# Turning the triangular inverse by 32x32 blocks on VectorE instead of on TensorE, and another order in the first feed-forward step

### What is the reference?

```python
# second block, the mixer whose scan is rewritten by chunks of 64 rows
def rwkv7_scan(r, decay, k, v, kk, a):
    def step(state, inp):
        r_t, w_t, k_t, v_t, kk_t, a_t = inp
        sa = jnp.einsum('bhvk,bhk->bhv', state, -kk_t)
        state = (state * w_t[:, :, None, :]
                 + sa[..., None] * (kk_t * a_t)[:, :, None, :]
                 + v_t[..., None] * k_t[:, :, None, :])
        y_t = jnp.einsum('bhvk,bhk->bhv', state, r_t)
        return state, y_t
...
# second block, the feed-forward and the embedding
        up = causal_dwconv(u @ w_up[i], conv_w[i], conv_b[i])
        gate, val = jnp.split(up, 2, axis=-1)
        f = (jax.nn.gelu(gate, approximate=True) * val) @ w_down[i]
        h = h + rms_norm_2(f, post_ffn_norm[i])
        e = p[i] @ w_ple[i]
        h = h + rms_norm_2(jax.nn.sigmoid(h @ w_ple_gate[i]) * e, ple_norm[i])
```

### What was edited?

- The transposes on TensorE and VectorE's copies of their results are gone. VectorE turns `yy` by 32x32 blocks straight into `xx`, for each part as soon as it is updated. Before the last level the inverse has only its 32x32 diagonal blocks, so turning these in place is the whole turn.
- Products that need the turned inverse on the other half of the partitions read `crossed`, a new tile that ScalarE fills with two copies of 64 partitions in each part. The layout of the products in PSUM changes with it.
- The kept products are spread otherwise: 14 and 9 tiles around the second grams (11 and 9 before), 2 or 3 tiles after a level's second products (3 before).
- VectorE's kept takes and the split of one weight slot move to other places in the levels.
- First step of the feed-forward: GpSimd zeroes the 2 border columns and starts the load of the embedding before it zeroes `y`; ScalarE and VectorE treat the embedding after the convolution's work.

```diff
--- before.py
+++ after.py
@@ -1447,48 +1447,37 @@
             m = pe.matmul(ps[at_[par], 4 + u // 8, 64 * (u % 8):64 * (u % 8) + 64],
                           t["ar"][at_[p], j, x, 0:64], t["bt"][at_[p], par, 4 * jj + x, :], start=True, stop=True)
         m.then_inc(S("grams"), 1)
-        kept_products(c, pe, 11)
+        kept_products(c, pe, 14)
         pe.wait_ge(S("grams_taken"), 3 * b + 1)
         grams(t["kt"], 2)
+        kept_products(c, pe, 9)
 
         def four(p):
 
             for x, q, jj in product(range(CHUNKS), range(2), range(2)):
-                yield q, jj, unit(jj, x, p), 8 * p + 2 * x + q, 8 * p + 4 * q + x, cuts[x]
-
-        def turn_y(p, bank):
-            for x in range(CHUNKS):
-                u = unit(0, x, p)
-                m = pe.transpose(ps[:, bank + p, 128 * x:128 * x + 128], t["yy_flat"][:, 64 * u:64 * u + 128], c.const("ident"))
-            m.then_inc(S("turn_done"), 1)
-
-        pe.wait_ge(S("grams_taken"), 3 * b + 2)
-        for p in range(2):
-            turn_y(p, 0)
-        kept_products(c, pe, 9)
-
+                yield q, jj, unit(jj, x, p), 8 * p + 4 * jj + x, at_[q ^ jj], t["crossed"][at_[1 - q], 4 * p + x, :] if jj else t["xx"][at_[q], unit(0, x, p), :], cuts[x]
+
+        pe.wait_ge(S("grams_taken"), 3 * b + 3)
         for level in range(1, 6):
             v = 2 * (5 * b + level - 1)
             pe.wait_ge(S("masked_ready"), 5 * b + level)
-            if level == 1:
-                pe.wait_ge(S("grams_taken"), 3 * b + 3)
-                pe.wait_ge(S("turn_ready"), v + 2)
             for p in range(2):
                 if level > 1:
                     pe.wait_ge(S("inverse_ready"), v - 2 + p + 1)
-                for q, jj, u, ux, ut, cut in four(p):
-                    m = pe.matmul(ps[at_[jj], 2 * p + q, cut], t["lm"][at_[q], u, :], t["yy"][at_[q], u, :], start=True, stop=True)
+                else:
+                    pe.wait_ge(S("grams_taken"), 3 * b + 2)
+                for q, jj, u, ut, at_t, turned_y, cut in four(p):
+                    m = pe.matmul(ps[at_t, 2 * p + jj, cut], t["lm"][at_[q], u, :], t["yy"][at_[q], u, :], start=True, stop=True)
                 m.then_inc(S("tm_done"), 1)
-                if level > 1:
-                    turn_y(p, 4)
             kept_products(c, pe, 4)
             for p in range(2):
+                pe.wait_ge(S("turn_ready"), v + p + 1)
+                pe.wait_ge(S("cross_ready"), v + p + 1)
                 pe.wait_ge(S("t_ready"), v + p + 1)
-                pe.wait_ge(S("turn_ready"), v + p + 1)
-                for q, jj, u, ux, ut, cut in four(p):
-                    m = pe.matmul(ps[at_[q], 2 * p + jj, cut], t["xx"][at_[jj], ux, :], t["tt"][at_[jj], ut, :], start=True, stop=True)
+                for q, jj, u, ut, at_t, turned_y, cut in four(p):
+                    m = pe.matmul(ps[at_[q], 2 * p + jj, cut], turned_y, t["tt"][at_t, ut, :], start=True, stop=True)
                 m.then_inc(S("inverse_done"), 1)
-            kept_products(c, pe, 3)
+            kept_products(c, pe, 3 if level in (3, 5) else 2)
 
         pe.wait_ge(S("inverse_ready"), 10 * b + 10)
         for src, base in ((t["bt_flat"], 0), (t["kt_flat"], 2), (t["v_flat"], 4)):
@@ -1625,6 +1614,11 @@
         for level in range(1, 6):
             for g in range(2):
                 v = 2 * (5 * b + level - 1) + g + 1
+                act.wait_ge(S("turn_ready"), v)
+                odd = t["xx"][:, 8 * g:8 * g + 8, :].rearrange("p (x j) i -> p x j i", j=2)[:, :, 1, :]
+                for q in range(2):
+                    m = act.copy(t["crossed"][64 * q:64 * q + 64, 4 * g:4 * g + 4, :], odd[64 - 64 * q:128 - 64 * q])
+                m.then_inc(S("cross_ready"), 1)
                 act.wait_ge(S("tm_done"), v)
                 act.copy(t["tt"][:, 8 * g:8 * g + 8, :].rearrange("p (k u) i -> p k (u i)", k=2),
                          ps[:, 2 * g:2 * g + 2, 0:256]).then_inc(S("t_ready"), 1)
@@ -1782,40 +1776,37 @@
         dve.tensor_tensor(t["yy"][:], t["yy"][:], mask("eye"), ALU.add).then_inc(S("grams_taken"), 1)
         y_of = lambda p: t["yy"][:, 8 * p:8 * p + 8, :].rearrange("p (x j) i -> p x j i", j=2)
 
-        def take_x(level, p, bank):
-
-            dve.wait_ge(S("turn_done"), 2 * (5 * b + level - 1) + p + 1)
-            dve.tensor_copy(t["xx"][:, 8 * p:8 * p + 8, :], ps[:, bank + p, :].rearrange("p (u i) -> p u i", u=8)).then_inc(S("turn_ready"), 1)
-
+        def turn(p):
+
+            dve.transpose(t["xx"][:, 8 * p:8 * p + 8, :], t["yy"][:, 8 * p:8 * p + 8, :]).then_inc(S("turn_ready"), 1)
+
+        dve.wait_ge(S("grams_taken"), 3 * b + 2)
+        for p in range(2):
+            turn(p)
         dve.wait_ge(S("grams"), 3 * b + 3)
         dve.tensor_tensor(t["la"][:], gram(2, 0), mask("before"), ALU.mult)
         dve.tensor_tensor(t["mk"][:], gram(2, 1), mask("upto"), ALU.mult).then_inc(S("grams_taken"), 1)
         dve.wait_ge(S("grams_taken"), 3 * b + 3)
-        for p in range(2):
-            take_x(1, p, 0)
         kept_take(c, dve, t, 6 * b)
         for level in range(1, 6):
-            if level > 1:
-                for p in range(2):
-                    take_x(level, p, 4)
             if level == 1:
-                lo_part(c, dve, n + 16, 0)
+                split_lo(c, dve, n + 16)
             elif level < 4:
                 lo_part(c, dve, n + 17, level - 2)
             else:
                 lo_part(c, dve, n + 18, level - 4)
+            if level == 3:
+                kept_take(c, dve, t, 6 * b + 1)
+            if level == 5:
+                kept_take(c, dve, t, 6 * b + 2)
             for p in range(2):
                 v = 2 * (5 * b + level - 1) + p + 1
                 dve.wait_ge(S("inverse_done"), v)
                 dve.tensor_tensor(y_of(p), y_of(p), ps[:, 2 * p:2 * p + 2, 0:256].rearrange("p j (x i) -> p x j i", x=CHUNKS),
                                   ALU.add).then_inc(S("inverse_ready"), 1)
                 dve.wait_ge(S("inverse_ready"), v)
-            if level == 1:
-                lo_part(c, dve, n + 16, 1)
-            if level == 2:
-                kept_take(c, dve, t, 6 * b + 1)
-            if level == 4:
-                kept_take(c, dve, t, 6 * b + 2)
+                if level < 5:
+                    turn(p)
         split_lo(c, dve, n + 19)
         st.did(dve.tensor_tensor(by_unit(t["bon"]), by_unit(t["bon"]), t["v"], ALU.mult))
         lv = t["la"][:].rearrange("p (q x j) i -> p q x j i", q=2, j=2)
@@ -2517,11 +2508,11 @@
     pre_root_act(c, act, t, 6, BOTH)
     split_hi(c, act, n + 8)
     scaled(0, 0, None)
+    split_hi(c, act, n + 9)
     gelu(0, None)
+    scaled(1, 0, None)
     act.wait_ge(S("late_in"), 32)
     act.copy(t["ple_hi"][:], t["ple"][:]).then_inc(S("ple_steps"), 1)
-    split_hi(c, act, n + 9)
-    scaled(1, 0, None)
     with act.Fori(0, FF_STEPS - 1) as i:
         for m in range(2, 14):
             split_hi(c, act, n + 8 + m, i, 12)
@@ -2636,11 +2627,11 @@
 def ffn_pool(c, t, pool, st, a):
     S = c.sem
     pool.wait_ge(S("stats_done"), 7)
-    pool.memset(c.y[:], 0.0).then_inc(S("down_taken"), 2)
     for x in range(2):
         m = pool.memset(t["up"][x][:, :, 0:2], 0.0)
     m.then_inc(S("zeros"), 1)
     pool.dma_start(t["ple"][:], a["ple_in"]).then_inc(S("late_in"), 16)
+    pool.memset(c.y[:], 0.0).then_inc(S("down_taken"), 2)
     pool.wait_ge(S("ff_f"), FF_STEPS)
     for x in range(2):
         pool.dma_start(t["conv"][x][:].rearrange("p j r -> p (j r)"), a["ple_gain"][x].partition_broadcast(P)).then_inc(S("late_in"), 16)
@@ -2687,13 +2678,13 @@
     split_lo(c, dve, n + 8)
     conv_tap(1, 0, 0, None)
     conv_tap(0, 0, 0, None)
-    dve.wait_ge(S("ple_steps"), 1)
-    dve.tensor_tensor(t["ple_lo"][:], t["ple"][:], t["ple_hi"][:].bitcast(F32), ALU.subtract).then_inc(S("ple_steps"), 1)
     taken(1, 0, None, n + 8)
     split_lo(c, dve, n + 9)
     conv_tap(1, 1, 0, None)
     conv_tap(0, 1, 0, None)
     product(0, None)
+    dve.wait_ge(S("ple_steps"), 1)
+    dve.tensor_tensor(t["ple_lo"][:], t["ple"][:], t["ple_hi"][:].bitcast(F32), ALU.subtract).then_inc(S("ple_steps"), 1)
     with dve.Fori(0, FF_STEPS - 1) as i:
         st.enter(i, 2)
         base = n + 8
@@ -2866,7 +2857,7 @@
             with ExitStack() as scope:
                 m = t["rw"] = place(scope, [
                     ("masks", [P, columns(CONSTS_RW)[1]]), ("lora_hi", [P, 3, SEQ], F32R), ("lora_lo", [P, 3, SEQ], F32R),
-                    ("ar_flat", [P, 4 * 4 * 2 * RW_N]), ("pb", [P, 4, RW_N]), ("sa", [P, 4, RW_N]), ("state", [P, 4, RW_N])] + [(f"rw_tile{n}", [P, 4 * SEQ]) for n in range(11)])
+                    ("ar_flat", [P, 4 * 4 * 2 * RW_N]), ("pb", [P, 4, RW_N]), ("sa", [P, 4, RW_N]), ("crossed", [P, 8, RW_N]), ("state", [P, 4, RW_N])] + [(f"rw_tile{n}", [P, 4 * SEQ]) for n in range(11)])
                 m.update(lasting)
                 m["of_mid"] = t["mid"]
```

(1 more changed line is left out.)

### Where does the old version spend its time?

One profiled execution on the slowest core, in us unless ns is written; L12 is line 12 of the kernel. 1 busy time (PEld: TensorE's weight loads), 2 busy tenths in 40 slices (PEclk: granted clock), 3 DMA queues, 4 the chain that ended last, 5 costly groups with the idle time before them and its releaser, 6 DMA issues.

```text
span 2455.7 us, 50974 instructions
## 1 busy us (share of the span) xinstructions
PE 2426.0 (99%) x21842; PEld 2375.7 (97%) x21842; DVE 1618.9 (66%) x1912; ACT 1185.1 (48%) x1648; POOL 107.5 (4%) x68
## 2 busy tenths in 40 slices
PE   8999999999999999999999999999999999999999
PEld 8999999999999999998999999999999999999987
DVE  6666667748556598586576555486666666666684
ACT  5444455644444583362456334564444434444564
POOL 0000000003500001002100000000000000000000
PEclk9999999999999999999999999999999999999999
DMA  6444444344555463252443655545555555555543
GB/s 238 161 165 155 154 154 154 138 172 174 185 183 184 171 248 139 105 189 88 143 167 138 225 187 183 180 176 189 188 184 183 184 185 187 188 188 188 205 172 137
DMA packets 59092, 425.57 MB, mean 173 GB/s; under 512 B 6576, under 2 KB 6704, under 8 KB 8400
## 3 DMA queue, kind: packets, MB, share of 16 engines
q1 hardware_dynamic: 58464, 421.68, 48.1%
q0 software_dynamic: 496, 1.90, 0.2%
HBM read 419.23 MB, written 4.33 MB: 172 GB/s over the span
## 4 chain that ended last, share of the span: by engine, by line
PE 93%; DVE 5%; ACT 1%; issue 1%; DMA 0%; POOL 0%; DVEq 0%; SPq 0%; ACTq 0%; POOLq 0%
PE banks L244 26%; PE banks L246 26%; PE banks L245 26%; DVE weights_lo_sb L207 2%; PE banks L298 1%; PE banks L2385 1%; PE banks L2386 1%; PE banks L2387 1%; PE banks L300 1%; PE banks L299 1%; PE banks L760 1%; PE banks L1480 1%; PE banks L573 0%; PE banks L776 0%; PE banks L1462 0%
## 5 line engine op out<-in xcount | busy, mean ns | idle before, releaser
L244 PE MATMUL banks<-xa_hi_sb,weights_hi_sb 128*128 128x256 f32 (+3 forms) x4290 | 1219.6, 284 | 13.1 <-DVE xa_lo_sb L337 9.4
L246 PE MATMUL banks<-xa_hi_sb,weights_lo_sb 128*128 128x256 f32 (+3 forms) x4290 | 1209.6, 282 | 0.0
L245 PE MATMUL banks<-xa_lo_sb,weights_hi_sb 128*128 128x256 f32 (+3 forms) x4290 | 1207.7, 282 | 0.0
L207 DVE TENSOR_TENSOR weights_lo_sb<-raw_weights_sb,weights_hi_sb 128x1024 fp32r<-128x1024 f32 x786 | 942.2, 1242 | 265.2 <-ACT weights_hi_sb L186 259.7
L186 ACT CAST weights_hi_sb<-raw_weights_sb 128x1024 fp32r<-128x1024 f32 x786 | 780.3, 1048 | 558.1 <-DMA raw_weights_sb<-weights 557.6
L244 PEld LDWEIGHTS banks<-xa_hi_sb,weights_hi_sb 128*128 128x128 f32 x4290 | 807.1, 188 | 17.2 <-issue 11.7
L245 PEld LDWEIGHTS banks<-xa_lo_sb,weights_hi_sb 128*128 128x128 f32 x4290 | 809.7, 189 | 0.2
L246 PEld LDWEIGHTS banks<-xa_hi_sb,weights_lo_sb 128*128 128x128 f32 x4290 | 808.0, 188 | 0.0
L244 PE MATMUL banks<-xb_hi_sb,weights_hi_sb 128*128 128x256 f32 (+1 forms) x688 | 196.6, 286 | 0.6 <-DVE o_sb L1042 0.3
L246 PE MATMUL banks<-xb_hi_sb,weights_lo_sb 128*128 128x256 f32 (+1 forms) x688 | 195.0, 283 | 0.0
L245 PE MATMUL banks<-xb_lo_sb,weights_hi_sb 128*128 128x256 f32 (+1 forms) x688 | 194.8, 283 | 0.0
(11 more groups left out here) (461 smaller groups left out, 2252.1 us busy)
## 6 DMA issues: line engine op xcount, KB each, us to landing
raw_weights_sb<-weights SPq DMA_DIRECT2D x393, 1024.0 KB, 4.8
h_sb<-h SPq DMA_DIRECT2D x4, 544.0 KB, 8.2
h_aside<-h_sb SPq DMA_DIRECT2D x1, 2176.0 KB, 9.5
h_sb<-h_aside SPq DMA_DIRECT2D x1, 2176.0 KB, 9.5
out<-y_sb SPq DMA_DIRECT2D x4, 512.0 KB, 2.7
conv_gate_sb<-ple_gain POOLq DMA_DIRECT2D x1, 512.0 KB, 4.6
conv_value_sb<-ple_gain POOLq DMA_DIRECT2D x1, 512.0 KB, 7.5
masks_sb<-consts_rw POOLq DMA_DIRECT2D x1, 448.0 KB, 5.6
```

What stands on the lines that cost most here:

```text
L207: dve.tensor_tensor(c.w_lo[n % RAW][:, half], c.raw[n % RAW][:, half], c.w_hi[n % RAW][:, half].bitcast(F32), ALU.subtract).then_inc(c.sem ...
L244: pe.matmul(out, w_hi[:, k, a], x_hi[:, tile, cols], start=begin, stop=False)
L245: pe.matmul(out, w_hi[:, k, a], x_lo[:, tile, cols], start=False, stop=False)
L246: done = pe.matmul(out, w_lo[:, k, a], x_hi[:, tile, cols], start=False, stop=end)
```

### What were the times without the change?

| what | value |
|---|---|
| median time of 3 runs | 2457.58 us |
| profiled execution, time / span | 2457.37 us / 2455.7 us |
| granted TensorE clock | 0.999 of full |
| TensorE busy | 2426.0 us (99%) |
| VectorE busy | 1618.9 us (66%) |
| ScalarE busy | 1185.1 us (48%) |
| GpSimd busy | 107.5 us (4%) |
| chain that ended last | TensorE 93%, VectorE 5% |
| first half: end of the first turns, next kept product starts (timeline) | 958.68 us |
| first half, level 1: second products start (timeline) | 964.75 us |
| first half: VectorE's copy of one turned part, 128x512 | 0.69 us |
| feed-forward start: VectorE waits for the zeros of `up` | 1.7 us |
| feed-forward start: VectorE waits for `ple_hi` | 1.7 us |

### Did it help?

Change in run time: -0.7%.

The changed kernel takes 2440.99 us (median of 6 runs, 2440.72 to 2441.62) against 2458.02 us before: ratio 0.993, 95% interval 0.9917 to 0.9943. That is 17.0 us less.

What follows compares the result with a forecast made beforehand. TensorE, busy 99% of the span, was taken as the bound: 11.0 us of transposes, 1.8 us of gram waits and 2.3 us in the feed-forward, less 2.2 us new waits and about 1 us for queueing, gave 2445.5 us, range 2441.5 to 2450.5.

Steps and rivals of the forecast that it cites:

- TensorE's queue is full: Whole kernel: TensorE busy 99% of the span, so what leaves its queue leaves the time if VectorE and ScalarE keep up.
- The transposes: Inversion, both halves: removing the turns from TensorE at levels 2 to 5 and the first turns saves 11.0 us.
- the new waits: Level changes: TensorE waits some 0.37 us for the second addition at three of four, adding 2.2 us in all.
- One sum there: Level changes: second addition ends 2.85 us after the second products, from start 0.77, two additions 1.41 and turn 0.69 us.
- VectorE's turn: Between a level's two additions on VectorE: estimated at 0.69 us, as the copy it replaces.
- The rival: Inversion levels: turn costs 3 us, each level waits over 4 us more, about 2475 us; chance of slower 0.02.
- ScalarE's two crossing copies: Inversion, on ScalarE: estimated at 0.4 us each, fitting behind the four tiles of filler.
- Moving three tiles of filler ahead of the second grams: Before each half's second grams: three tiles, worth about 1.06 us, fill TensorE's 0.9 us wait; 1.8 us saved in all.
- VectorE's additions: Each level: two additions take 1.41 us on VectorE and start 0.77 us after the second products.
- The feed-forward's new order: Feed-forward: VectorE reaches two weight splits earlier, so TensorE's 2.3 us of waits for them go.
- for queueing: Whole kernel: about 1 us of the net 12.9 us gain kept back.
- 12.9 us forecast before the holding back: Whole kernel: net gain, 15.1 us removed from TensorE less 2.2 us of new waits.

### Why was the prediction wrong by 4.5 us, and what in it was right?

The prediction said faster, 2445.5 us with a range of 2441.5 to 2450.5 us; the kernel takes 2440.99 us, 17.0 us less than before. The main cause is the one named: TensorE's queue is full, and 80 transposes left it. Put back on TensorE with their results unused, they made the changed kernel 9.2 us slower (2450.21 us).

- The transposes were priced at 11.0 us of TensorE, from the starts of groups in the timeline, and the new waits at 2.2 us, so 8.8 us net. Right: with the transposes put back the kernel was 9.2 us slower, and in the trace the two inversions (each from the first grams of a half to the turns after its level 5) were 8.9 us longer. The new wait was forecast as 0.37 us at three of four level changes, and the trace shows that: 64 products in 1.46 us instead of 1.09 us. One sum there is slightly off (1.41, 0.77 and 0.69 us make 2.87, not 2.85 us) and changed nothing.
- VectorE's turn was taken to cost what the copy cost, 0.69 us. It takes 0.71 us. The Trainium skill, page "Vector Engine (DVE) Microarchitecture Reference", section "The reshape front-end and per-opcode configuration", says the 32x32 transpose sustains one element per cycle per lane; the trace agrees as far as it goes, with 0.71 us for 512 elements a lane against 0.69 us for a plain copy of as many. The rival, a turn of 3 us and 2475 us in all, fell; its 3 us came from no measured row. ScalarE's two crossing copies were taken as 0.4 us each, also without a row. They take 0.40 us, 0.82 us a pair, and are hidden behind the four tiles of filler.
- Moving three tiles of filler ahead of the second grams was priced at 1.8 us, the two waits of 0.9 us there. Those waits went, but the new spread did more: alone, in the kernel before, it saved 3.9 us. It also removed two stretches, listed as 0.8 and 1.6 us, in which TensorE stood without any releaser. **This is the step that failed: these 2.4 us stood in the list of waits of the kernel before, and I put them at nothing in the sum.** They were no chance. They showed again, 0.8 and 1.4 us, in a kernel that differs from the one before only in the feed-forward. A block of TensorE's instructions started only when a 1 MB weight load had gone through, 8.0 and 8.7 us after the last block. With only that load sent off 2.5 to 2.8 us later, the block passed ahead of it, both stretches went, and the kernel before took 2455.08 us instead of 2457.70 us. In its trace the two inversions were 2.9 us shorter, so the stretches cost 2.9 us, more than the idle time in the list.
- The new spread of the filler also needs VectorE's new order, which the prediction did not say. It counted VectorE's additions from 0.77 us after the start of the second products, which holds while VectorE is free. In the kernel before, with the new spread alone, TensorE waited 1.3 us in four places for these additions, as they stood behind a half of a weight split that took 2.36 us. In the changed kernel the same subtraction takes 1.18 us, VectorE is idle 0.9 to 1.3 us before each first addition, and the additions start some 0.76 us after the products. Why the subtraction took twice as long in the kernel before is open; six times it did, each directly behind VectorE's copy of a turned part, which the change takes away, but twice behind such a copy it took only 1.22 us.
- The feed-forward's new order was priced at the 2.3 us of TensorE's waits there. Alone it saved 2.6 us by the timed runs and 2.8 us by the trace of its stretch. Right in mechanism, a little small.
- One microsecond was held back "for queueing". Nothing of the kind showed.

The sum: 12.9 us forecast before the holding back, 2.9 us for the two stretches and 0.5 us in the feed-forward make 16.3 us. The traces show 16.5 us in the two inversions and the feed-forward, 13.7 and 2.8 us; the 0.2 us between the two lie in the inversions and weren't traced to a row. By kernels, in the traces: the new spread alone took 3.4 us off the inversions; VectorE's and ScalarE's new work with the transposes still on TensorE took off another 1.3 us, the waits for the additions; taking the transposes away took off 8.9 us; and the feed-forward's new order 2.8 us. That makes 16.5 us with rounding. The two profiled spans differ by 16.2 us, as the part ahead of the inversions happened to be 0.3 us longer in the changed kernel. The medians differ by 17.0 us, or by 16.7 us against the 23 later runs of the kernel before.

With the old spread of filler the changed kernel took 2444.16 us in four runs, 3.2 us more than with the new one. Two such stretches were back, and they made up the 1.7 us by which its inversions were longer. The rest of the 3.2 us can't be told from the scatter: the four runs differ by 3.2 us among themselves.

### What carries over to other kernels?

In a kernel whose matrix engine is never idle, a piece of work is worth its issue time from group start to group start, and moving it to an engine with slack gives that back, less the waits that one can count beforehand from the other engines' durations. Before leaving an idle row without a releaser out of the sum, look at the DMA rows just ahead of it. If a block of instructions started only as a large load ended, take the row as systematic, as both were here, and expect a change in the order of work or of loads to move it. A load that isn't needed for long can be held back so that the block passes first; here that was worth 2.6 us. And an idle row is not the whole price of a pause: 2.4 us in the list cost 2.9 us from landmark to landmark.

### What was not expected of the hardware?

TensorE stood still because a block of its instructions came late behind a weight load, in a program whose lists of waits show no releaser for it. In the kernel before, two blocks started 8.0 and 8.7 us after the one before, and the pauses cost 1.0 and 1.9 us; in the changed kernel with the old spread of filler, 7.4 and 7.0 us, and 1.1 and 0.7 us. In each of these cases, and in both halves of the kernel before with only the new feed-forward order, TensorE went on 2.2 to 2.5 us after the late block had started, though the block's packet takes only some 0.9 us.

The distance between blocks alone doesn't decide. In the kernel before another block started 8.1 us after the one before it and cost under 0.1 us; with the new feed-forward order that one started 8.5 us after and cost 0.3 us. In the kernel before with the new spread blocks came up to 7.2 us apart in the inversions and no pause showed. In the changed kernel they are at most 6.5 us apart there, and nothing was lost either. How far TensorE's stream was ahead of its blocks at these moments wasn't measured.
